# Joining two of the six partial products of a split-FP32 matmul for the last 236 tokens

## The chip, the cores and the metric

The kernel runs on one core of a Trainium2 chip. Times are device microseconds of that core. TensorE (PE) multiplies, VectorE (DVE) and ScalarE (ACT) do the elementwise work, SyncE (SP) issues the loads from HBM. TensorE's clock is granted at one of two levels, 1.2 or 2.4 GHz; the profile gives it as a share of the higher one.

## The reference

A two-layer decoder trunk on 520 tokens (512 of a prompt, 8 single decode steps), width 1024. Each layer is an FFN, a mixer of three head groups, and a second FFN, each between two RMS norms:

```python
def swiglu(x, wg, wu, wd):
    return (jax.nn.silu(x @ wg) * (x @ wu)) @ wd
...
        h = h + 0.5 * rms_norm(swiglu(rms_norm(h, nr[0]), p['ffn_gate'][0], p['ffn_up'][0], p['ffn_down'][0]), nr[1])
        m, st = token_mix(rms_norm(h, nr[2]), pos0, None if past_fn is None else past_fn(l), p)
        h = h + rms_norm(m, nr[3])
        h = h + 0.5 * rms_norm(swiglu(rms_norm(h, nr[4]), p['ffn_gate'][1], p['ffn_up'][1], p['ffn_down'][1]), nr[5])
```

`token_mix` projects the 1024 inputs to 22 tiles of 128 columns (`w_in`), runs attention, a convolution and a recurrent mixer on them, and projects back (`w_out`). The FFN's inner width is 2816, 22 tiles of 128.

## The kernel before

All activations stand transposed: a tile is 128 features by 520 tokens. Weights come from HBM in units of 128 output features by 8 input chunks (`UK = 8`; a down projection's 22 chunks are units of 8, 8 and 6). Every FP32 matmul is made of three FP32R products, each with a cycle per column: a weight unit `nat` is split by ScalarE into a rounded high part `wH` (`act_unit`, L539) and by VectorE into the rest `wL` (`dve_unit`, L543); inputs are split likewise into `xnH`/`xnL` (FFN and mixer input) and `actH`/`actL` (FFN inner tiles). The product is wH·xH + wH·xL + wL·xH, summed in PSUM.

A PSUM bank holds 512 FP32 columns, so the 520 tokens are two halves of 260 in two banks (`pair(b)`), and an input chunk costs six products. `pe_unit` (L546) issues them for most of the program; `pe_products` (L325) issues three of one half, in `pe_entry` and at the ends of the projections. Each product loads its own weights.

The order of the work is written out by hand for each engine, with semaphores between them:

- `pe_entry` (L367): while VectorE and ScalarE make the first half of the new residual and its split tile by tile, TensorE works on the first three units of the next projection in that half; then the second half. `act_h_root` (L409) gives the root of the mean square, `dve_recip` (L464) its reciprocal, and only then the fourth unit runs.
- FFN: 44 units, gate and up in turn, `unit_done` counting them. A chunk is one gate and one up unit. `dve_ffn`: VectorE multiplies the gate result by `rstd` (L630), splits the weights of the next chunk's two units, multiplies the up result (L636), takes the product with the Silu (L640) and the low part of the result (L644). `act_ffn`: ScalarE splits the next two units, computes Silu (L615), rounds the product to `actH` (L618). The first two chunks are written out, the others are a loop. The weights of the fifth unit are split by VectorE in the second chunk, behind all of the first.
- Down projection: 8 output tiles. `act_out` copies each tile out of PSUM (L697) and squares it (L698), VectorE sums the squares (L682). The last tile is made in halves (`pe_out_end`).
- Mixer: 22 input tiles by `dve_project` (L970), then its three groups, then the output projection of 8 tiles from `mH`/`mL`.

A weight slot (there are four) is loaded again as soon as `unit_done` frees it.

Of the kernel before, what the change touches and what calls it, by code (L numbers as in the profile page):

```python
# [24 lines left out]
P = 128  # L25
DEPTH, D, SEQ, DEC = 2, 1024, 512, 8
TOK = SEQ + DEC
HALF = TOK // 2
# [30 lines left out]
def constants():  # L59
# [75 lines left out]
    "ml_ready nat_full0 nat_full1 nat_full2 nat_full3 nm_ready norms_in o_mm o_out o_used odroot om_ready "  # L135
    "osq_ready oss_ready ot_ready p_exp p_used page_in pe_in pool_stage pool_step pt_a pt_d pt_ready pv_ready "
# [4 lines left out]
    "y_masked y_mm y_out y_st y_t z_ready z_used zb_ready "  # L141
# [36 lines left out]
def trunk(nc, a, o):  # L178
    es = ExitStack()
    with es:  # L180
# [5 lines left out]
        def S(name):  # L186
            return sems[name]
# [40 lines left out]
        xnH = over("xnH", at_x, 0, [P, KC, TOK], F32R)  # L228
        xnL = over("xnL", at_x, KC * TOK, [P, KC, TOK], F32R)
# [3 lines left out]
        actH = over("actH", at_a, 0, [P, FC, TOK], F32R)  # L233
        actL = over("actL", at_a, FC * TOK, [P, FC, TOK], F32R)
# [21 lines left out]
        f_v = fT[:, :].rearrange("p (c t) -> p c t", t=TOK)  # L256
        proj = mix[:, :].rearrange("p (c t) -> p c t", t=TOK)
# [6 lines left out]
        def halves(v):  # L264
            return v.rearrange("p (h n) -> p h n", h=2)

        def pair(b):

            return ps[:, b:b + 2, 0:HALF]

# [18 lines left out]
        def mm_tokens(pe, bank, w, x, first, last):  # L289

            for h in range(2):
                ins = pe.matmul(ps[:, bank + h, 0:HALF], w, x[:, h * HALF:(h + 1) * HALF], start=first, stop=last)  # L292
            return ins


        def half(h):
            return slice(h * HALF, (h + 1) * HALF)
# [51 lines left out]
        def pe_out_sums(pe, e, h):  # L349
# [2262 lines left out]
```

## Time and profile before

| | us |
|---|---|
| median of three runs | 2693.18 (2692.99 to 2696.13) |
| profiled execution: span, first to last instruction | 2687.8 |
| TensorE busy in the span | 2556.4 (95%), 22567 matmuls |
| VectorE busy | 1415.2 (53%) |
| ScalarE busy | 845.8 (31%) |

The page tells of the profiled execution only its span; the times of the runs include what lies around it. The mean granted clock of the span is 0.960. A matmul's record begins when the one before it has streamed, and records overlap, so what a matmul costs is read from start to start.

### The profile page before, as it was taken

How to read it: one execution, taken by the hardware profiler on the slowest of the kernel's cores; microseconds unless marked ns; L12 is line 12 of the kernel's file. 1: busy time of each engine (PE TensorE's matmuls, PEld its weight loads, DVE VectorE, ACT ScalarE, POOL GpSimd, SP SyncE). 2: the span in 40 equal slices, each digit the busy share in tenths (PEclk: the TensorE clock that was granted, in tenths of full speed). 3: DMA queues.
4: the chain of work that ended last, by engine and by line, in shares of the span. 5: the costliest groups of instructions: out<-in, count | busy, mean ns of one | idle time of the engine just before them, and what ended most of it. 6: DMA issues, size and time to landing. Idle time of an engine off the chain costs nothing.

```text
span 2687.8 us, 52677 instructions
## 1 busy us (share of the span) xinstructions
PE 2556.4 (95%) x22567; PEld 2429.7 (90%) x22567; DVE 1415.2 (53%) x2057; ACT 845.8 (31%) x1514; POOL 55.9 (2%) x56
## 2 busy tenths in 40 slices
PE   7999999998989989999989999999999998999998
PEld 5999998997768889999989999989877787999997
DVE  3444325865776664442264442278577766544423
ACT  4222224234421342222242222231444213322222
POOL 0000000010010000000000000000100000000000
PEclk9999999997889999999999999999969899999998
DMA  3332334412020222333323333343300202223332
GB/s 105 89 93 86 91 93 100 106 46 85 1 63 15 76 63 87 93 94 87 90 69 94 92 88 92 90 117 79 103 8 20 57 24 63 87 86 93 90 94 68
DMA packets 406367, 206.86 MB, mean 77 GB/s; under 512 B 51604, under 2 KB 403646, under 8 KB 406128
## 3 DMA queue, kind: packets, MB, share of 16 engines
q1 hardware_dynamic: 406208, 204.55, 26.9%
q8 instruction: 123, 2.02, 0.3%
q14 instruction: 36, 0.29, 0.0%
HBM read 197.86 MB, written 11.30 MB: 78 GB/s over the span
## 4 chain that ended last, share of the span: by engine, by line
PE 86%; DVE 9%; ACT 3%; issue 1%; DMA 0%; POOL 0%; SPq 0%; DVEq 0%; ACTq 0%; POOLq 0%
PE ps L555 21%; PE ps L558 20%; PE ps L556 20%; PE ps L1437 3%; PE ps L329 2%; PE ps L292 2%; PE ps L1415 2%; PE ps L1398 2%; PE ps L330 2%; PE ps L331 2%; PE ps L365 1%; PE ps L1313 1%; PE ps L1967 1%; DVE rstd L464 1%; PE ps L2042 1%
## 5 line engine op out<-in xcount | busy, mean ns | idle before, releaser
L555 PE MATMUL ps<-xnH,wH 128*128 128x260 f32 x3232 | 845.5, 283 | 8.3 <-DVE wL L543 4.9
L556 PE MATMUL ps<-xnL,wH 128*128 128x260 f32 x3232 | 840.7, 282 | 0.0
L558 PE MATMUL ps<-xnH,wL 128*128 128x260 f32 x3232 | 650.2, 283 | 0.0
L555 PEld LDWEIGHTS ps<-xnH,wH 128*128 128x128 f32 x3232 | 609.3, 189 | 11.8 <-ACT rstd L409 5.9
L556 PEld LDWEIGHTS ps<-xnL,wH 128*128 128x128 f32 x3232 | 607.3, 188 | 0.2
L543 DVE TENSOR_TENSOR wL<-nat,wH 128x1024 fp32r<-128x1024 f32 (+1 forms) x336 | 390.0, 1182 | 400.4 <-ACT wH L539 399.2
L558 PEld LDWEIGHTS ps<-xnH,wL 128*128 128x128 f32 x3232 | 497.5, 188 | 0.0
L539 ACT ACTIVATE wH<-nat 128x1024 fp32r<-128x1024 f32 (+1 forms) x336 | 343.2, 1024 | 414.8 <-DMA nat<-in_ffn_down 182.2
L556 PE MATMUL ps<-actL,wH 128*128 128x260 f32 x1296 | 338.7, 283 | 0.0
L555 PE MATMUL ps<-actH,wH 128*128 128x260 f32 x1296 | 338.7, 283 | 0.0
L558 PE MATMUL ps<-actH,wL 128*128 128x260 f32 x1296 | 261.0, 282 | 0.0
L556 PEld LDWEIGHTS ps<-actL,wH 128*128 128x128 f32 x1296 | 244.2, 188 | 0.0
L555 PEld LDWEIGHTS ps<-actH,wH 128*128 128x128 f32 x1296 | 243.8, 188 | 0.1
L618 ACT ACTIVATE actH<-sg 128x520 f32 (+1 forms) x88 | 56.2, 639 | 489.5 <-DVE sg L640 489.5
L558 PEld LDWEIGHTS ps<-actH,wL 128*128 128x128 f32 x1296 | 199.7, 188 | 0.0
L636 DVE TENSOR_TENSOR ps<-ps,rstd 128x520 f32<-128x520 f32 x88 | 62.2, 707 | 222.9 <-PE ps L558 222.9
L630 DVE TENSOR_TENSOR sg<-ps,rstd 128x520 f32<-128x520 f32 x88 | 61.5, 699 | 213.2 <-PE ps L558 213.0
L329 PE MATMUL ps<-xnH,wH 128*128 128x260 f32 x288 | 102.0, 354 | 22.4 <-DVE xnL L478 22.2
L1451 ACT ACTIVATE big<-ps,wks 128x31 f32<-128x31 f32 (+4 forms) x192 | 83.5, 457 | 124.1 <-DVE wks L1497 124.1
L1437 PEld LDWEIGHTS ps<-fT,wks 128*128 128x128 f32 x640 | 84.8, 213 | 25.3 <-issue 20.8
L644 DVE TENSOR_TENSOR actL<-sg,actH 128x520 f32 (+1 forms) x88 | 61.7, 701 | 79.9 <-ACT actH L618 79.9
L615 ACT ACTIVATE sg<-sg 128x520 f32<-128x520 f32 x88 | 56.2, 639 | 136.0 <-DVE sg L630 136.0
(372 smaller groups left out, 3505.0 us busy)
## 6 DMA issues: line engine op xcount, KB each, us to landing
nat<-in_ffn_gate SPq DMA_DIRECT2D x88, 512.0 KB, 3.7
nat<-in_ffn_up SPq DMA_DIRECT2D x88, 512.0 KB, 3.7
nat<-in_ffn_down SPq DMA_DIRECT2D x64, 512.0 KB, 3.6
nat<-in_w_in SPq DMA_DIRECT2D x36, 512.0 KB, 3.7
nat<-in_ffn_down SPq DMA_DIRECT2D x32, 384.0 KB, 3.2
nat<-in_w_out SPq DMA_DIRECT2D x48, 128.0 KB, 2.7
big<-in_cmp_w SPq DMA_DIRECT2D x8, 512.0 KB, 7.1
nat<-in_w_in SPq DMA_DIRECT2D x16, 256.0 KB, 3.3
```

The source lines that it names most:

```text
L329: pe.matmul(out, wH[:, slot(u), k, :], xh, start=first, stop=False)
L539: act.activation(wH[:, slot(u), 0:nk, :], nat[:, slot(u), 0:nk, :], ACT.Copy).then_inc(S("hi_ready"), 1)
L543: dve.tensor_tensor(wL[:, slot(u), 0:nk, :], nat[:, slot(u), 0:nk, :], wH[:, slot(u), 0:nk, :].bitcast(F32), ALU.subtract).then_inc(S("lo_ ...
L555: pe.matmul(out, wH[:, slot(u), k, :], x[:, t], start=first and k == 0, stop=False)
L556: pe.matmul(out, wH[:, slot(u), k, :], xl[:, k0 + k, t], start=False, stop=False)
L558: ins = pe.matmul(ps[:, bank + h, 0:HALF], wL[:, slot(u), k, :], x[:, half(h)], start=False, stop=last and k == nk - 1)
L615: act.activation(sg[:, c, :], sg[:, c, :], ACT.Silu).then_inc(S("sg_ready"), 1)
L630: dve.tensor_tensor(halves(sg[:, c, :]), pair(4 * c), halves(rstd[:, :]), ALU.mult)\
L636: dve.tensor_tensor(pair(4 * c + 2), pair(4 * c + 2), halves(rstd[:, :]), ALU.mult)\
L644: dve.tensor_tensor(lo, sg[:, c:c + 1, :], hi.bitcast(F32), ALU.subtract).then_inc(S("gu_used"), 1)
L1437: ins = pe.matmul(ps[:, 6 + k % 2, h * HD:(h + 1) * HD], PT[0:kk, u % 2, g, c + n * P:c + (n + 1) * P], v[:, g * HD:(g + 1) * HD], start=n ...
L1451: ins = act.activation(prob[:, u % 2, g, c:c + nk], ps[:, 2 * (u % 2) + g, c:c + nk], ACT.Exp, scale=SCALE, bias=negm[:, n:n + 1], accum_o ...
```

## The change

The tokens are cut at 284 instead of 260: `side(b, 0)` is the last 284 columns of one bank, `side(b, 1)` the first 236 of the next, so that `pair(b)` is one run of 520. The high and low input parts are now one array (`xn`, `acts`), and for the 236 later tokens one product of 472 columns takes wH with both, the low part's result landing in a second piece of the same bank (`rest(b)`). `pe_joined` issues it and the product with wL, in place of three.

The second piece is added later. In the FFN's gate and up tiles and the mixer's first five tiles ScalarE copies it to SBUF (`act_part`, into `spare`, a part of `fT`), and VectorE adds it to the first piece in PSUM (`dve_part`) ahead of the multiply. In the down projection VectorE adds it from PSUM to the tile that ScalarE copied out (`f_joined`), and the square is then taken from SBUF. The mixer tiles from the sixth on, the output projection and the last tile of each down projection keep six products a chunk. In an entry the first three units' earlier tokens keep their three products, and their later tokens get the joined two. Semaphores of three early loads are merged to make room for the new ones.

```diff
-HALF = TOK // 2
+SPLIT = 284
+LATE = TOK - SPLIT
...
-        xnH = over("xnH", at_x, 0, [P, KC, TOK], F32R)
-        xnL = over("xnL", at_x, KC * TOK, [P, KC, TOK], F32R)
+        xn = over("xn", at_x, 0, [P, 2, KC, TOK], F32R)
+        xnH, xnL = xn[:, 0], xn[:, 1]
...
+        spare = fT[:, 0:2 * LATE].rearrange("p (s n) -> p s n", s=2)
...
-            return ps[:, b:b + 2, 0:HALF]
+            return flat[:, (b + 1) * 512 - SPLIT:(b + 1) * 512 + LATE]
+
+        def side(b, h):
+
+            return ps[:, b + 1, 0:LATE] if h else ps[:, b, 512 - SPLIT:512]
+
+        def rest(b):
+
+            return ps[:, b + 1, LATE:2 * LATE]
...
-            return slice(h * HALF, (h + 1) * HALF)
+            return slice(SPLIT, TOK) if h else slice(0, SPLIT)
...
-        def pe_products(pe, u, k, bank, h, xh, xl, kx, first, last):
-
-            out, t = ps[:, bank + h, 0:HALF], half(h)
-            xh, xl = (xh[kx] if xh is mH else xh[:, kx, :])[:, t], xl[:, kx, t]
+        def pe_products(pe, u, k, bank, h, x, kx, first, last):
+
+            out, t = side(bank, h), half(h)
+            xh, xl = (v[:, t] for v in ((mH[kx], mL[:, kx, :]) if x is mL else (x[:, 0, kx, :], x[:, 1, kx, :])))
             pe.matmul(out, wH[:, slot(u), k, :], xh, start=first, stop=False)
             pe.matmul(out, wH[:, slot(u), k, :], xl, start=False, stop=False)
             return pe.matmul(out, wL[:, slot(u), k, :], xh, start=False, stop=last)
+
+        def pe_joined(pe, u, k, bank, x, kx, first, last):
+
+            t = half(1)
+            both = ps[:, bank + 1, 0:2 * LATE].rearrange("p (s n) -> p s n", s=2)
+            pe.matmul(both, wH[:, slot(u), k, :], x[:, :, kx, t], start=first, stop=False)
+            return pe.matmul(side(bank, 1), wL[:, slot(u), k, :], x[:, 0, kx, t], start=False, stop=last)
...
-                        ins = pe_products(pe, u0 + i, k, 2 * i, h, xnH, xnL, k, k == 0, k == KC - 1)
-                        if h and k == KC - 1:
-                            ins.then_inc(S("unit_done"), 1)
+                        if h == 0:
+                            pe_products(pe, u0 + i, k, 2 * i, 0, xn, k, k == 0, k == KC - 1)
+                        else:
+                            ins = pe_joined(pe, u0 + i, k, 2 * i, xn, k, k == 0, k == KC - 1)
+                            if k == KC - 1:
+                                ins.then_inc(S("unit_done"), 1)
...
-        def pe_unit(pe, u, bank, xh, xl, k0=0, nk=UK, first=True, last=True, j=None, wait_x=None):
+        def pe_unit(pe, u, bank, x, k0=0, nk=UK, first=True, last=True, j=None, wait_x=None, joined=True):
 
             pe.wait_ge(S("lo_ready"), count(u + 1, j))
             for k in range(nk):
                 if wait_x is not None:
                     pe.wait_ge(S(wait_x), at(wait_x, k + 1))
-                for h in range(2):
-                    out, t = ps[:, bank + h, 0:HALF], half(h)
-                    x = xh[k0 + k] if xh is mH else xh[:, k0 + k, :]
-                    pe.matmul(out, wH[:, slot(u), k, :], x[:, t], start=first and k == 0, stop=False)
-                    pe.matmul(out, wH[:, slot(u), k, :], xl[:, k0 + k, t], start=False, stop=False)
-                for h in range(2):
-                    ins = pe.matmul(ps[:, bank + h, 0:HALF], wL[:, slot(u), k, :], x[:, half(h)], start=False,
-                                    stop=last and k == nk - 1)
+                start, stop = first and k == 0, last and k == nk - 1
+                pe_products(pe, u, k, bank, 0, x, k0 + k, start, stop)
+                if joined:
+                    ins = pe_joined(pe, u, k, bank, x, k0 + k, start, stop)
+                else:
+                    ins = pe_products(pe, u, k, bank, 1, x, k0 + k, start, stop)
             ins.then_inc(S("unit_done"), 1)
...
+        def joins(f, n, j):
+
+            n += 2 * FC * (2 * lay[0] + f) + JOINED * (lay[0] + f)
+            return n if j is None else j * 4 + n
+
+        def act_part(act, x, bank):
+            act.activation(spare[:, x % 2, :], rest(bank), ACT.Copy).then_inc(S("part_out"), 1)
+
+        def dve_part(dve, x, bank, n):
+
+            dve.wait_ge(S("part_out"), n)
+            dve.tensor_tensor(side(bank, 1), side(bank, 1), spare[:, x % 2, :], ALU.add).then_inc(S("part_added"), 1)
+            dve.wait_ge(S("part_added"), n)
 
         def act_ffn(act, f):
 
             def chunk(c, j=None):
-                if c or j is not None:
-                    for n in range(2):
-                        act_unit(act, U_UP[f] + 2 * c + n + 2, j=j)
+                ahead = c or j is not None
+                if ahead:
+                    act_unit(act, U_UP[f] + 2 * c + 2, j=j)
+                act.wait_ge(S("unit_done"), count(U_UP[f] + 2 * c + 1, j))
+                act_part(act, 0, 4 * c)
+                if ahead:
+                    act_unit(act, U_UP[f] + 2 * c + 3, j=j)
                 act.wait_ge(S("gr_ready"), chunks(f, c + 1, j))
                 act.activation(sg[:, c, :], sg[:, c, :], ACT.Silu).then_inc(S("sg_ready"), 1)
+                act.wait_ge(S("unit_done"), count(U_UP[f] + 2 * c + 2, j))
+                act_part(act, 1, 4 * c + 2)
                 act.wait_ge(S("gm_ready"), chunks(f, c + 1, j))
                 dst = actH[:, c:c + 1, :] if j is None else actH[:, bass.ds(j * 2 + c, 1), :]
...
-                dve.wait_ge(S("unit_done"), count(U_UP[f] + 2 * c + 1, j))
-                dve.tensor_tensor(halves(sg[:, c, :]), pair(4 * c), halves(rstd[:, :]), ALU.mult)\
-                    .then_inc(S("gr_ready"), 1)
+                dve_part(dve, 0, 4 * c, joins(f, 2 * c + 1, j))
+                dve.tensor_tensor(sg[:, c, :], pair(4 * c), rstd[:, :], ALU.mult).then_inc(S("gr_ready"), 1)
                 if c or j is not None:
                     for n in range(2):
                         dve_unit(dve, U_UP[f] + 2 * c + n + 2, j=j)
-                dve.wait_ge(S("unit_done"), count(U_UP[f] + 2 * c + 2, j))
-                dve.tensor_tensor(pair(4 * c + 2), pair(4 * c + 2), halves(rstd[:, :]), ALU.mult)\
-                    .then_inc(S("ur_ready"), 1)
+                dve_part(dve, 1, 4 * c + 2, joins(f, 2 * c + 2, j))
+                dve.tensor_tensor(pair(4 * c + 2), pair(4 * c + 2), rstd[:, :], ALU.mult).then_inc(S("ur_ready"), 1)
...
+                pe_unit(pe, u, 2 * (m % 2), acts, k0, nk, k0 == 0, k0 + nk == FC, joined=m < KC - 1)
...
+                if m < KC - 1:
+                    dve.wait_ge(S("f_out"), outs_before(e) + m + 1)
+                    dve.tensor_tensor(f_v[:, m, half(1)], f_v[:, m, half(1)], rest(2 * (m % 2)), ALU.add)\
+                        .then_inc(S("f_joined"), 1)
...
-                act.activation(halves(f_v[:, m, :]), pair(2 * (m % 2)), ACT.Copy).then_inc(S("f_out"), 1)
-                act.activation(halves(sq[:, m % 2, :]), pair(2 * (m % 2)), ACT.Square).then_inc(S("fq_ready"), 1)
+                act.activation(f_v[:, m, :], pair(2 * (m % 2)), ACT.Copy).then_inc(S("f_out"), 1)
+                act.wait_ge(S("f_joined"), (KC - 1) * (2 * lay[0] + f) + m + 1)
+                act.activation(sq[:, m % 2, :], f_v[:, m, :], ACT.Square).then_inc(S("fq_ready"), 1)
...
+        JOINED = 5
+
+        def tile_bank(c):
+
+            return 2 * c if c < 4 else 2 * (c % 2)
...
-            for c in range(2, NPROJ):
-                if c + 2 < NPROJ:
+            for c in range(NPROJ):
+                if 2 <= c < NPROJ - 2:
                     act_unit(act, U_IN + c + 2)
+                if c < JOINED:
+                    act.wait_ge(S("unit_done"), count(U_IN + c + 1, None))
+                    if c >= 2:
+                        act.wait_ge(S("part_added"), joins(1, c - 1 - JOINED, None))
+                    act_part(act, c, tile_bank(c))
...
-            dve.wait_ge(S("unit_done"), count(U_IN + c + 1, None))
-            dve.tensor_tensor(halves(proj[:, c, :]), pair(2 * c if c < 4 else 2 * (c % 2)), halves(rstd[:, :]), ALU.mult)\
+            if c < JOINED:
+                dve_part(dve, c, tile_bank(c), joins(1, c + 1 - JOINED, None))
+            else:
+                dve.wait_ge(S("unit_done"), count(U_IN + c + 1, None))
+            dve.tensor_tensor(proj[:, c, :], pair(tile_bank(c)), rstd[:, :], ALU.mult)\
```

TensorE in `pe_unit` at the FFN's start, the first two input chunks of the fourth unit, before and then after (ps is PSUM):

```order
L555 MATMUL ps<-xnH,wH 128x260 [waits lo_ready,hroot]
L556 MATMUL ps<-xnL,wH 128x260
L555 MATMUL ps<-xnH,wH 128x260
L556 MATMUL ps<-xnL,wH 128x260
L558 MATMUL ps<-xnH,wL 128x260 x2
L555 MATMUL ps<-xnH,wH 128x260
L556 MATMUL ps<-xnL,wH 128x260
L555 MATMUL ps<-xnH,wH 128x260
L556 MATMUL ps<-xnL,wH 128x260
L558 MATMUL ps<-xnH,wL 128x260 x2
```

```order
L338 MATMUL ps<-xn,wH 128x284 [waits lo_ready,hroot]
L339 MATMUL ps<-xn,wH 128x284
L340 MATMUL ps<-xn,wL 128x284
L346 MATMUL ps<-xn,wH 128x472
L347 MATMUL ps<-xn,wL 128x236
L338 MATMUL ps<-xn,wH 128x284
L339 MATMUL ps<-xn,wH 128x284
L340 MATMUL ps<-xn,wL 128x284
L346 MATMUL ps<-xn,wH 128x472
L347 MATMUL ps<-xn,wL 128x236
```

Two of the chunk's products on the second half's tokens become one, and the wL product of the first half moves ahead of it.

VectorE at the start of an FFN, from the second reciprocal to the split of the fifth and sixth unit, before and after (fT holds the spare pieces):

```order
L464 RECIPROCAL rstd<-rstd 128x260 [waits hroot,recip]
L630 TENSOR_TENSOR sg<-ps,rstd 128x520 [waits unit_done,recip]
L636 TENSOR_TENSOR ps<-ps,rstd 128x2x260 [waits unit_done]
L640 TENSOR_TENSOR sg<-sg,ps 128x520 [waits sg_ready,ur_ready]
L644 TENSOR_TENSOR actL<-sg,actH 128x520 [waits ah_ready]
L630 TENSOR_TENSOR sg<-ps,rstd 128x520 [waits unit_done]
L543 TENSOR_TENSOR wL<-nat,wH 128x1024 [waits hi_ready] x2
L636 TENSOR_TENSOR ps<-ps,rstd 128x2x260 [waits unit_done]
```

```order
L483 RECIPROCAL rstd<-rstd 128x236 [waits hroot,recip]
L636 TENSOR_TENSOR ps<-ps,fT 128x236 [waits part_out,recip]
L667 TENSOR_TENSOR sg<-ps,rstd 128x520 [waits part_added]
L636 TENSOR_TENSOR ps<-ps,fT 128x236 [waits part_out]
L672 TENSOR_TENSOR ps<-ps,rstd 128x520 [waits part_added]
L675 TENSOR_TENSOR sg<-sg,ps 128x520 [waits sg_ready,ur_ready]
L678 TENSOR_TENSOR acts<-sg,acts 128x520 [waits ah_ready]
L636 TENSOR_TENSOR ps<-ps,fT 128x236 [waits part_out]
L667 TENSOR_TENSOR sg<-ps,rstd 128x520 [waits part_added]
L562 TENSOR_TENSOR wL<-nat,wH 128x1024 [waits hi_ready] x2
L636 TENSOR_TENSOR ps<-ps,fT 128x236 [waits part_out]
```

Three adds stand ahead of the split that was behind one chunk's work and a multiply, each waiting for a copy by ScalarE.

ScalarE in the same place, from the square ahead of the root on, before (seven operations) and after (eleven):

```order
L431 ACTIVATE sq<-hT 128x260 [waits hs_used]
L409 ACTIVATE rstd<-ps,cst 128x260 [waits hs_used]
L615 ACT_TABLE_LOAD
L615 ACTIVATE sg<-sg 128x520 [waits gr_ready]
L618 ACTIVATE actH<-sg 128x520 [waits gm_ready]
L539 ACTIVATE wH<-nat 128x1024 [waits nat_full0]
L539 ACTIVATE wH<-nat 128x1024 [waits nat_full1]
```

```order
L450 ACTIVATE sq<-hT 128x236 [waits hs_used]
L428 ACTIVATE rstd<-ps,cst 128x236 [waits hs_used]
L631 ACTIVATE fT<-ps 128x236 [waits unit_done]
L650 ACT_TABLE_LOAD
L650 ACTIVATE sg<-sg 128x520 [waits gr_ready]
L631 ACTIVATE fT<-ps 128x236 [waits unit_done]
L655 ACTIVATE acts<-sg 128x520 [waits gm_ready]
L558 ACTIVATE wH<-nat 128x1024 [waits nat_full0]
L631 ACTIVATE fT<-ps 128x236 [waits unit_done]
L558 ACTIVATE wH<-nat 128x1024 [waits nat_full1]
L650 ACTIVATE sg<-sg 128x520 [waits gr_ready]
```

The second copy stands behind the first Silu, the third between the splits of the fifth and the sixth unit.

## Rows read from the trace of the kernel before

**Rows 1.** The page: the span; busy time, share of the span and instructions of an engine.
```profile
span 2687.8 us, 52677 instructions
...
PE 2556.4 (95%) x22567; PEld 2429.7 (90%) x22567; DVE 1415.2 (53%) x2057; ACT 845.8 (31%) x1514; POOL 55.9 (2%) x56
```

**Rows 2.** Window 65.9 to 311 us: length, busy PE, PEld, DVE, ACT, POOL; granted clock; DMA.
```profile
65.90:311.00 245.10, 245.10 (x2045) 245.10 (x2046) 107.81 (x127) 69.15 (x84) 0.00 (x0) 1.00 0.31 91
```

**Rows 3.** Groups by line on TensorE: count, then us busy and mean ns of one.
```profile
L555 PE MATMUL ps<-xnH,wH 128*128 128x260 f32 x3232 | 845.5, 283 | 8.3 <-DVE wL L543 4.9 <-ACT rstd L409 3.4
...
L292 PE MATMUL ps<-big,cst 128*128 128x260 f32 x32 | 7.7, 382 | 0.0
...
L1301 PE MATMUL ps<-cst,big 128*128 128x128 f32 x32 | 3.8, 273 | 0.0
```

**Rows 4.** Timeline before an idle stretch: start us, length us, engine (PEld loads weights), line.
```profile
936.16 0.28 PE L330 MATMUL ps<-mL,wH 128*128 128x260 f32 x1
936.17 0.19 PEld L331 LDWEIGHTS ps<-mHc,wL 128*128 128x128 f32 x1
936.29 0.28 PE L331 MATMUL ps<-mHc,wL 128*128 128x260 f32 x1
...
937.54 0.71 PE L353 MATMUL ps<-rstd,cst 128*128 128x260 f32 x2 [0.97 <-DVE rstd L682]
```

**Rows 5.** Timeline of products of 64 columns in plain F32, at full clock.
```profile
749.27 1.50 PE L1437 MATMUL ps<-fT,wks 128*128 128x64 f32 x12
749.33 1.31 PEld L1437 LDWEIGHTS ps<-fT,wks 128*128 128x128 f32 x11
```

**Rows 6.** Waits of TensorE over the span: total us, times, longest.
```profile
PE ps L329 <- DVE xnL L478: 22.2, 16, 3.7
...
PE ps L555 <- DVE wL L543: 4.9, 4, 1.2
```

**Rows 7.** Timeline of TensorE at the first FFN's start: fourth and fifth unit.
```profile
58.60 0.39 PE L555 MATMUL ps<-xnH,wH 128*128 128x260 f32 x1 [0.57 <-ACT rstd L409]
...
65.85 0.39 PE L555 MATMUL ps<-xnH,wH 128*128 128x260 f32 x1 [1.24 <-DVE wL L543]
```

**Rows 8.** Timeline of VectorE, then ScalarE, in the same place.
```profile
60.48 0.70 DVE L630 TENSOR_TENSOR sg<-ps,rstd 128x520 f32<-128x520 f32 x1
61.09 0.70 DVE L636 TENSOR_TENSOR ps<-ps,rstd 128x520 f32<-128x520 f32 x1
61.95 0.70 DVE L640 TENSOR_TENSOR sg<-sg,ps 128x520 f32<-128x520 f32 x1 [0.16 <-ACT sg L615]
...
64.58 2.35 DVE L543 TENSOR_TENSOR wL<-nat,wH 128x1024 fp32r<-128x1024 f32 x2
...
61.21 0.64 ACT L615 ACTIVATE sg<-sg 128x520 f32<-128x520 f32 x1 [1.35 <-DVE sg L630]
62.68 0.64 ACT L618 ACTIVATE actH<-sg 128x520 fp32r<-128x520 f32 x1 [0.83 <-DVE sg L640]
63.22 1.99 ACT L539 ACTIVATE wH<-nat 128x1024 fp32r<-128x1024 f32 x2
```

**Rows 9.** Groups by line on ScalarE and VectorE.
```profile
L404 ACT ACTIVATE fT<-ps 128x260 f32<-128x260 f32 x8 | 3.0, 380 | 11.5 <-PE ps L331 11.5
...
L464 DVE RECIPROCAL rstd<-rstd 128x260 f32<-128x260 f32 x24 | 42.6, 1774 | 27.0 <-ACT rstd L409 27.0
...
L1494 DVE TENSOR_TENSOR ps<-ps,cst 128x256 f32<-128x256 f32 x32 | 13.8, 432 | 6.6 <-PE ps L1398 6.0
```

**Rows 10.** TensorE behind two longer idle stretches, and the windows behind them.
```profile
427.14 0.71 PE L356 MATMUL ps<-sq,cst 128*128 128x260 f32 x2 [2.46 <-ACT sq L405]
...
944.84 1.67 PE L356 MATMUL ps<-sq,cst 128*128 128x260 f32 x3 [4.19 <-ACT sq L396]
...
428.30:431.80 3.50, 3.50 (x17) 3.31 (x16) 1.78 (x6) 1.29 (x4) 0.00 (x0) 0.51 0.21 62
...
944.84:950.60 5.76, 5.76 (x20) 5.18 (x21) 3.12 (x8) 2.01 (x6) 0.00 (x0) 0.50 0.00 0
```

More of the change, by code:

```diff
@@ L291, in mm_tokens @@
             for h in range(2):
-                ins = pe.matmul(ps[:, bank + h, 0:HALF], w, x[:, h * HALF:(h + 1) * HALF], start=first, stop=last)
+                ins = pe.matmul(side(bank, h), w, x[:, half(h)], start=first, stop=last)
             return ins
         def half(h):
-            return slice(h * HALF, (h + 1) * HALF)
+            return slice(SPLIT, TOK) if h else slice(0, SPLIT)
         ENDS = 3 * DEPTH
@@ L364, in pe_h_sums @@
                 pe.wait_ge(S("froot"), 2 * (e - 1) + h + 1)
-            pe.matmul(ps[:, 6 + h, 0:HALF], ones, sq[:, k % 2, half(h)], start=k == 0, stop=k == KC - 1)\
+            pe.matmul(side(6, h), ones, sq[:, k % 2, half(h)], start=k == 0, stop=k == KC - 1)\
                 .then_inc(S("hs_used"), 1)
@@ L886, in pe_project @@
                 pe.wait_ge(S("p_used"), at("p_used", c - 1 if c >= 6 else c - 3))
-                pe_unit(pe, U_IN + c, 2 * (c % 2), xnH, xnL)
+                pe_unit(pe, U_IN + c, 2 * (c % 2), xn, joined=c < JOINED)
                 if c == 17:
@@ L1126, in dve_conv_centre @@
             for t in range(2):
-                ins = dve.scalar_tensor_tensor(out=halves(cT[:, t, :]), in0=pair(4), scalar=-1 / 256,
-                                               in1=halves(cT[:, t, :]), op0=ALU.mult, op1=ALU.add)
+                ins = dve.scalar_tensor_tensor(out=cT[:, t, :], in0=pair(4), scalar=-1 / 256,
+                                               in1=cT[:, t, :], op0=ALU.mult, op1=ALU.add)
             link(ins)
@@ L1857, in pe_lora @@
                 for h in range(2):
-                    ins = pe.matmul(ps[:, 2 + 4 * (x % 2) + h, 0:HALF], lora[r0:r1, m * P:(m + 1) * P],
-                                    xm[r0:r1, 6, h * HALF:(h + 1) * HALF], start=True, stop=True)
+                    ins = pe.matmul(side(2 + 4 * (x % 2), h), lora[r0:r1, m * P:(m + 1) * P],
+                                    xm[r0:r1, 6, half(h)], start=True, stop=True)
                 ins.then_inc(S("lora_mm"), 1)
@@ L2288, in dve_rw_out @@
             for m in range(2):
-                ins = dve.scalar_tensor_tensor(out=halves(oT[:, m, :]), in0=pair(2 * m), scalar=-1 / HD,
-                                               in1=halves(oT[:, m, :]), op0=ALU.mult, op1=ALU.add)
+                ins = dve.scalar_tensor_tensor(out=oT[:, m, :], in0=pair(2 * m), scalar=-1 / HD,
+                                               in1=oT[:, m, :], op0=ALU.mult, op1=ALU.add)
             link(ins)
@@ L2407, in dve_wout_add @@
             if h is None:
-                v, p = halves(f_v[:, m, :]), pair(b)
+                v, p = f_v[:, m, :], pair(b)
             else:
-                v, p = f_v[:, m, half(h)], ps[:, b + h, 0:HALF]
+                v, p = f_v[:, m, half(h)], side(b, h)
             dve.tensor_tensor(v, v, p, ALU.add).then_inc(S("fb_out"), 1)
```

72 lines of the change are left out of this document (34 added, 38 removed).

## The prediction

> **What bounds the kernel now.** I read first the busy times [rows 1]: TensorE is busy for 95% of the span, VectorE for 53%, ScalarE for 31%. So the question is what one matmul costs, and where TensorE waits. The window of the first FFN's loop [rows 2] has no idle time on TensorE: 245.10 us for 2045 matmuls, 119.9 ns each, at the full granted clock (2.4 GHz). There 260 columns at one a cycle would be 108.3 ns, so each product pays 11.6 ns beyond its columns, and one input chunk (six products) costs 6 x 119.9 = 719.4 ns.
>
> The change keeps the columns: 3 x 284 + 472 + 236 = 1560 = 6 x 260. What it can save on TensorE is therefore what a product costs beyond its columns, and the whole forecast hangs on what these 11.6 ns are. Three readings are open: a fixed price of each product, a price of each column, or a floor under a pair of weight load and product.
>
> The rows speak on the floor. A matmul's record lasts its streaming plus a constant: plain F32 products take two cycles a column, and their records of 128 and 260 columns last 273 and 382 ns [rows 3], less 106.7 and 216.7 that is 166 and 165. The FP32R product of 260 columns lasts 283 ns [rows 3], so it streams for 117, not 108. If it only waited for its weights, the last product before an idle stretch would tell: its record is the same 0.28 us although no load follows it [rows 4]. And a load starts within 0.01 us of the product before it [rows 4], as it does where the stream is the limit; where the load is the limit, with 64 columns, the loads are a pace of (1.31 - 0.19) / 10 = 112 ns apart, and start 0.06 us behind the products [rows 5]. So 112 ns is the floor that I use for a load, and the 117 ns is the stream's own. Rows of plain F32 (166 and 165) have an extra that does not grow with the columns, so I take the 11.6 ns as fixed.
>
> **TensorE, term by term.** A joined chunk becomes three products of 284 columns (118.3 + 11.6 = 129.9 ns each), one of 472 (196.7 + 11.6 = 208.3) and one of 236 (98.3 + 11.6 = 109.9, under the load's 112): 389.7 + 208.3 + 112 = 710.0 ns, 9.4 less than now. Joined are 44 units x 8 chunks in four FFN passes (1408), 7 output tiles x 22 chunks in four down projections (616) and 5 tiles x 8 in two mixers (80): 2104 chunks, and as many matmuls fewer (22567 - 2104 = 20463). The fourth unit of each FFN, 32 chunks, ends in a wait (below), where its gain is lost: 2072 x 9.4 ns = **-19.5 us**. Bounds: the 236-column product at 110 to 118 ns (a load beside a full-rate stream has no row), -24 to -7; the two runs of the 472 columns' input, which no row shows, 0 to +5 ns, up to +10 us, taken as 0, since the nearest rows, one run each, show nothing of the kind.
>
> The other chunks keep six products, now split 284/236: 17 mixer tiles x 8 and 8 output-projection tiles x 8 in two layers, and the last tile's 22 in four down projections, 272 + 128 + 88 = 488. Each costs 389.7 + 3 x 112 = 725.7, 6.3 more: **+3.1 us**.
>
> The Trainium skill, "TensorE: Matmul & The Clock Gate", section on the back-to-back issue gap, gives columns / 2.4 + 2.5 ns for a warm product, and under LDWEIGHTS 128 / 1.2 = 106.7 ns for a load. By that 260 columns would be 110.8 ns, and [rows 2] shows 119.9: the rule does not hold for these products. Followed all the same, an estimate from it has 665 ns before and 3 x 120.8 + 199.2 + 106.7 = 668 after, no gain at all from the joining.
>
> **The start of each FFN.** This is where the added copies and adds are not hidden. Today TensorE waits twice there [rows 7]: 0.57 us for the root, then 1.24 us for the weights of the fifth unit, whose split VectorE reaches only after the first chunk of the FFN is through [rows 8]. From the fourth unit's start at 58.60, right behind the root, to the fifth unit's at 65.85 it is 7.25 us. Now each gate or up result takes a ScalarE copy of 236 columns (260 take 0.36 to 0.39 us, [rows 9]; 0.34) and a VectorE add (256 columns in PSUM take 0.43, [rows 9]; 0.40) ahead of the multiply, and the second copy stands behind the Silu. I walk the chain anew, with 0.16 us between an operation and one on its result and 0.03 to 0.10 from engine to engine as in [rows 8]: reciprocal of 236 columns (260 take 1.77, [rows 9]) to 60.28 us, add to 60.68, gate multiply to 61.54, Silu to 62.25, copy to 62.6, add to 63.05, up multiply to 63.9, product to 64.8, copy to actH to 65.5; then ScalarE first splits the fifth unit (one of the two in 1.99 us) and then copies the third result, to 66.7; add to 67.15, gate multiply to 68.0, and the VectorE split starts at 67.9 instead of 64.58. The fifth unit starts at 69.2: +3.3 us, in four passes **+13.4 us**. Below it cannot go to nothing: the add stands in the chain three times. Bounds 10 to 16.
>
> TensorE then idles from 64.4 to 69.2 us, 4.8 us. The clock: where TensorE idled 2.46 and 4.19 us, the clock stood at half (1.2 GHz) for 3.5 us behind the first and 5.8 us behind the second [rows 10]; behind today's 1.24 us it stayed full [rows 2, 7]. Half of 3.5 us is lost: 1.7 us, four times **+6.8 us** (0 to 4 x 2.9 = 11.6).
>
> Inside the loop the same copies and adds are hidden. VectorE works 107.81 of 245.10 us there and ScalarE 69.15 [rows 2]. Behind a finished gate unit VectorE now needs copy, add, multiply and split, 0.4 + 0.5 + 0.8 + 1.2 = 2.9 us, before the unit after the next has its weights, and TensorE is 5.7 us in the up unit; PSUM banks come back two chunks later. What is queued behind ScalarE's new waits is the split of the unit after that, due 11 us later. In the down projection the add stands between copy and square: about 1.2 us later, with a whole tile (15.8 us) of room. The mixer's fifth unit, whose split the same copies and adds put off, does not wait for it today (the four waits in [rows 6] are the FFNs'), and I count nothing there.
>
> **Halves of 284 and 236.** In the entries VectorE feeds TensorE in the first half (22.2 us of waits for xnL in all, [rows 6]): 24 columns more at 1.02 ns (520 columns less 256, (0.70 - 0.43) / 264, [rows 8, 9]) in three operations x eight tiles is 0.6 us, with a longer reciprocal 0.8; the second half, where TensorE is the limit, gives nothing back. Six entries: 0 to 4.1 us, taken as **+3**, since the first half also waits on ring buffers. The unjoined end of each down projection does 14 chunks of the wide half and 8 of the narrow one ahead of its first sum: 0.42 - 0.19 = 0.2 us, **+1** in four.
>
> **The sum.** -19.5 + 3.1 + 13.4 + 6.8 + 3 + 1 = **+7.8 us**. The profiled execution's span is 2687.8 us [rows 1]; the median of the runs, 2693.18, lies 5.4 above it, and I leave these as they are: 2687.8 + 7.8 + 5.4 = **2701.0 us**. With the bounds of its terms this case reaches from 2691 to 2713.
>
> **Rivals.**
> Floor: a pair costs at least 119.9 ns, and a longer stream its columns + 2.3 (F32's 128 columns in [rows 3] leave room for no more). Then 3 x 120.6 + 199 + 119.9 = 680.7 ns, -38.7 x 2072 = -80.2, and +2.1 x 488 = +1; with the start's 13.4 + 6.8 and 3, **2637 us**, faster. It decides from about 20 ns per chunk on, where the start is paid. For it: the pace hardly differs over the kernel. Against it: 0.28 us for the last product [rows 4] and the loads' early starts.
> Per column: the stream runs at 117 / 260 = 0.45 ns a column, + 2.9. Then 3 x 130.7 + 215.3 + 112 = 719.4: no gain; 488 x 8.7 = +4.2; with 13.4 + 6.8 + 4 **2722 us**. For it: the 117 ns itself; no row has an FP32R product of another width.
> Short product: under 260 columns the FP32R product could fall to the plain rate, 2 cycles a column, and the joining would not do what it says: 199 ns for 236 columns, +87 ns x (2104 + 3 x 488), about **3010 us**. No row shows it.
> Hidden start: the chain ahead of the fifth unit overlaps after all: 2701 - 20 = **2681 us**. The order of the two engines speaks against it.
>
> **Chances.** A difference under 0.2% (5.4 us) is about what a measurement cannot tell from none: 2687.8 to 2698.6. Fixed price 0.35, of it 0.12 within and 0.23 slower; per column 0.22, slower; floor 0.32, faster; hidden start 0.06, faster; short product 0.05, slower. Faster 0.38, same 0.12, slower 0.50. The range takes in the floor and the per-column case with some of their own width, 2632 to 2726, and leaves out the short product and the outer ends, about 1 in 10. The likeliest case's own range is 2691 to 2713.
>
> **What would show it.** The start-to-start times in a joined chunk: 130, 130, 130, 208 and 112 ns for the fixed price; 121, 121, 121, 199, 120 for the floor. The gap ahead of each fifth unit: about 4.8 us, with half clock behind it. No idle time of TensorE inside the FFN and down loops. I am wrong if a loop window comes to 681 or 719 ns a chunk, or if the gap at the FFN's start stays near 1.2 us.

## The result

The changed kernel takes 2713.53 us (median of 4 runs, 2709.87 to 2717.48); the kernel before took 2693.09 beside it (4 runs, 2691.46 to 2696.13). The ratio is 1.0078, 95% interval 1.0064 to 1.0093: slower, by 20 us. The forecast was 2701.0, range 2632 to 2726. The sign and the range held; the mechanism that I thought likeliest did not, as the pieces below show.

From the page of the changed kernel, against [rows 1]:

```profile
span 2708.1 us, 49123 instructions
...
PE 2556.4 (94%) x20463; PEld 2372.4 (88%) x20463; DVE 1502.4 (55%) x2271; ACT 906.7 (33%) x1700; POOL 55.8 (2%) x56
```

TensorE does the 20463 products that were forecast, 2104 fewer, and is busy for the same 2556.4 us. So the products that went saved nothing on balance. Its waits, against [rows 6]:

```profile
PE ps L338 <- DVE wL L562: 15.7, 4, 3.9
```

The four waits for the fifth unit's weights grew from 4.9 to 15.7 us. Here is the chain of the first one, VectorE, then ScalarE, then TensorE (start us, length us, line), against [rows 7, 8]:

```profile
60.79 0.41 DVE L636 TENSOR_TENSOR ps<-ps,fT 128x236 f32<-128x236 f32 x1
61.24 0.70 DVE L667 TENSOR_TENSOR sg<-ps,rstd 128x520 f32<-128x520 f32 x1
62.90 0.41 DVE L636 TENSOR_TENSOR ps<-ps,fT 128x236 f32<-128x236 f32 x1 [0.96 <-ACT fT L631]
...
66.68 0.41 DVE L636 TENSOR_TENSOR ps<-ps,fT 128x236 f32<-128x236 f32 x1 [0.50 <-ACT fT L631]
67.13 0.70 DVE L667 TENSOR_TENSOR sg<-ps,rstd 128x520 f32<-128x520 f32 x1
67.75 2.35 DVE L562 TENSOR_TENSOR wL<-nat,wH 128x1024 fp32r<-128x1024 f32 x2
```

```profile
61.97 0.64 ACT L650 ACTIVATE sg<-sg 128x520 f32<-128x520 f32 x1 [1.39 <-DVE sg L667]
62.52 0.35 ACT L631 ACTIVATE fT<-ps 128x236 f32<-128x236 f32 x1
...
65.36 1.04 ACT L558 ACTIVATE wH<-nat 128x1024 fp32r<-128x1024 f32 x1
66.30 0.35 ACT L631 ACTIVATE fT<-ps 128x236 f32<-128x236 f32 x1
...
69.02 0.40 PE L338 MATMUL ps<-xn,wH 128*128 128x284 f32 x1 [3.93 <-DVE wL L562]
```

VectorE waits 0.96 us for the second copy, which stands behind the Silu, and 0.50 for the third, which stands behind the split: the order of the two engines is as forecast, and the split of the fifth unit starts at 67.75 us, 8.7 behind the fourth unit's start at 59.08 (forecast 9.3: 67.9 less 58.60). Two windows behind such a wait, in the first and the second FFN pass (length, busy PE, granted clock, DMA share, GB/s):

```profile
69.00:72.60 3.60, 3.58 (x16) 0.63 0.00 0
989.90:993.50 3.60, 3.60 (x14) 0.50 0.02 5
```

The clock falls to half there, as forecast; behind the 1.24 us of before it had stayed full [rows 2, 7].

Last, one chunk of a down projection at full clock:

```profile
340.19 0.30 PE L338 MATMUL ps<-acts,wH 128*128 128x284 f32 x1
340.33 0.29 PE L339 MATMUL ps<-acts,wH 128*128 128x284 f32 x1
340.46 0.29 PE L340 MATMUL ps<-acts,wL 128*128 128x284 f32 x1
340.59 0.37 PE L346 MATMUL ps<-acts,wH 128*128 128x472 f32 x1
340.80 0.27 PE L347 MATMUL ps<-acts,wL 128*128 128x236 f32 x1
340.91 0.30 PE L338 MATMUL ps<-acts,wH 128*128 128x284 f32 x1
```

From start to start 0.72 us, the same as six products of 260 columns. The mean over the stretch is 134.4, 131.7, 130.9, 214.7 and 108.2 ns, 719.9 in all; in the FFN's loop it is 721.65 (each from one start to the same start dozens of chunks later). Before it was 719.5 and 719.2. The joining saved nothing. The same by count, a window of the FFN's loop before and after (length by count, times the products of a chunk; a product at an edge makes it up to 1 ns low):

```profile
76.00:294.00 218.00, 218.00 (x1821) 1.00 0.31 91
76.00:300.00 224.00, 224.00 (x1553) 1.00 0.31 91
```

Six of the first are 718 ns, five of the second 721.

**Where the 20.3 us of span are**, stretch by stretch of the two profiled executions (from the start of one landmark product to the next): from the fourth unit's start to the end of each FFN's up part +5.04, +5.77, +5.01 and +5.76, 21.6 in all; the four down projections +1.5; the mixers' input tiles +1.9; the six entries, the start and the end +1.1; the output projections +0.2; the middle of the two mixers, -5.95. No work was added or taken there, but for the wider cut of the last four input tiles, 0.3 us each time. So that last one is scatter: the middle of the first mixer (end of the eighteenth input tile to first output product) took 336.9 us in the kernel before, 331.9 in the changed one, and 340.3, 337.5 and 345.4 in three kernels below that don't touch it either. A stretch that moves by 13.5 us between executions can hide such differences in the total, so the experiments are read from their stretches first.

### The profile page after: what moved, and what is told of

Read it like the earlier page. It is cut to its first block, busy times and chain, and to the rows that moved or that the text cites. A ratio compares the mean times of both kernels' runs of the same rounds, so it can differ in the third digit from the quotient of the medians.

```text
span 2708.1 us, 49123 instructions
## 1 busy us (share of the span) xinstructions
PE 2556.4 (94%) x20463; PEld 2372.4 (88%) x20463; DVE 1502.4 (55%) x2271; ACT 906.7 (33%) x1700; POOL 55.8 (2%) x56
## 4 chain that ended last, share of the span: by engine, by line
PE 85%; DVE 10%; ACT 3%; issue 1%; DMA 1%; POOL 0%; SPq 0%; DVEq 0%; ACTq 0%; POOLq 0%
PE ps L346 17%; PE ps L338 14%; PE ps L340 14%; PE ps L339 14%; PE ps L347 8%; PE ps L1488 2%; PE ps L301 2%; PE ps L1466 2%; PE ps L1449 1%; PE ps L381 1%; PE ps L1364 1%; PE ps L2018 1%; DVE rstd L483 1%; PE ps L2093 1%; ACT big L1502 1%
## 5 line engine op out<-in xcount | busy, mean ns | idle before, releaser
L338 PE MATMUL ps<-xn,wH 128*128 128x284 f32 x2032 | 614.4, 302 | 39.3 <-DVE xn L497 20.1
L340 PE MATMUL ps<-xn,wL 128*128 128x284 f32 x2032 | 598.3, 294 | 0.0
L339 PE MATMUL ps<-xn,wH 128*128 128x284 f32 x2032 | 597.7, 294 | 0.0
L346 PE MATMUL ps<-xn,wH 128*128 128x472 f32 x1488 | 562.1, 381 | 2.9 <-DVE xn L497 2.5
L338 PEld LDWEIGHTS ps<-xn,wH 128*128 128x128 f32 x2032 | 389.4, 192 | 88.8 <-DVE xn L497 24.8
L347 PE MATMUL ps<-xn,wL 128*128 128x236 f32 x1488 | 405.8, 273 | 0.0
L339 PEld LDWEIGHTS ps<-xn,wH 128*128 128x128 f32 x2032 | 394.4, 194 | 1.8
L340 PEld LDWEIGHTS ps<-xn,wL 128*128 128x128 f32 x2032 | 390.0, 192 | 0.0
L346 PEld LDWEIGHTS ps<-xn,wH 128*128 128x128 f32 x1488 | 281.6, 189 | 14.0 <-DVE xn L497 10.6
L347 PEld LDWEIGHTS ps<-xn,wL 128*128 128x128 f32 x1488 | 281.8, 189 | 0.0
L338 PE MATMUL ps<-acts,wH 128*128 128x284 f32 (+1 forms) x792 | 234.0, 295 | 0.0
L346 PE MATMUL ps<-acts,wH 128*128 128x472 f32 x616 | 232.1, 377 | 0.0
L339 PE MATMUL ps<-acts,wH 128*128 128x284 f32 (+1 forms) x792 | 231.1, 292 | 0.0
L340 PE MATMUL ps<-acts,wL 128*128 128x284 f32 (+1 forms) x792 | 230.7, 291 | 0.0
L631 ACT ACTIVATE fT<-ps 128x236 f32<-128x236 f32 x186 | 67.9, 366 | 435.5 <-PE ps L347 435.5
L338 PEld LDWEIGHTS ps<-acts,wH 128*128 128x128 f32 x792 | 148.9, 188 | 16.9
L339 PEld LDWEIGHTS ps<-acts,wH 128*128 128x128 f32 x792 | 150.9, 191 | 0.2
```

The source lines that it names most:

```text
L346: pe.matmul(both, wH[:, slot(u), k, :], x[:, :, kx, t], start=first, stop=False)
L347: return pe.matmul(side(bank, 1), wL[:, slot(u), k, :], x[:, 0, kx, t], start=False, stop=last)
L631: act.activation(spare[:, x % 2, :], rest(bank), ACT.Copy).then_inc(S("part_out"), 1)
```

## The experiments

Two questions: is it the chain at the FFN's start that costs the 5 us a pass, and what is the price of an FP32R product, if not 11.6 ns beyond its columns?

**The start of the FFN.** In the changed kernel the fifth unit's split is taken out of the chain. The lines below are cut down to what is new in the first chunk; its second copy and the fifth unit's split leave their old places, and the loop's chunks keep their order:

```diff
 # ScalarE, first chunk of an FFN
                 act_part(act, 0, 4 * c)
+                act.wait_ge(S("unit_done"), count(U_UP[f] + 2 * c + 2, j))
+                act_part(act, 1, 4 * c + 2)
+                act_unit(act, U_UP[f] + 4)
                 act.wait_ge(S("gr_ready"), chunks(f, c + 1, j))
...
 # VectorE
                 dve_part(dve, 1, 4 * c + 2, joins(f, 2 * c + 2, j))
+                dve_unit(dve, U_UP[f] + 4)
...
 # TensorE
-                    pe.wait_ge(S("gu_used"), chunks(f, c - 1, j))
+                    pe.wait_ge(S("gm_ready"), chunks(f, c - 1, j))
```

> The changed kernel, with the fifth unit's split taken out of the first chunk's chain: in an FFN's first chunk ScalarE copies both pieces first, then splits the fifth unit, then does the Silu; VectorE splits the unit right behind the up add; TensorE's second chunk pair waits for the product with the Silu, not for the low part behind it. Theory start chain (copy, add, multiply hold back the fifth unit's split, and the half clock behind the wait is its child): the gap ahead of each fifth unit falls from 3.93 us to under 0.5, the half clock behind it is gone, 4 x (3.6 + 1.7) = 21 us less than the changed kernel, about 2692 us. Rival (the FFN's extra 5 to 6 us is products slowed in the loop by the added reads and writes of PSUM): the gap goes, but the loop's chunks stay longer by the same, 4 x 2.7 = 11 us less at most, about 2702. Rival (another wait takes its place, the PSUM banks or the loads): gap of 2 us or more, about 2705.

Measured: 2686.07 us (10 runs), ratio to the kernel before 0.9978 (0.9961 to 0.9996). VectorE, then ScalarE, then TensorE in the same place:

```profile
61.59 0.40 DVE L636 TENSOR_TENSOR ps<-ps,fT 128x236 f32<-128x236 f32 x1
62.04 1.23 DVE L562 TENSOR_TENSOR wL<-nat,wH 128x1024 fp32r<-128x1024 f32 x1
63.18 0.70 DVE L680 TENSOR_TENSOR ps<-ps,rstd 128x520 f32<-128x520 f32 x1
63.99 0.70 DVE L683 TENSOR_TENSOR sg<-sg,ps 128x520 f32<-128x520 f32 x1
```

```profile
60.88 1.06 ACT L558 ACTIVATE wH<-nat 128x1024 fp32r<-128x1024 f32 x1 [1.60 <-DMA nat<-in_ffn_gate]
...
64.56 0.27 PE L347 MATMUL ps<-xn,wL 128*128 128x236 f32 x1
64.82 0.40 PE L338 MATMUL ps<-xn,wH 128*128 128x284 f32 x1
```

The split is done at 63.27 us, 1.3 before the last product of the fourth unit starts. TensorE has no idle time in place of the 3.93 us: the fifth unit starts 0.26 us behind the fourth's last product, where such a product takes 0.11, and just behind the product with the Silu, which it now waits for and which ends at 64.69. The clock behind it stays full (length; busy PE, PEld, DVE, ACT, POOL; granted clock; DMA share, GB/s):

```profile
64.70:68.20 3.50, 3.50 (x25) 3.29 (x24) 2.78 (x5) 2.74 (x5) 0.00 (x0) 1.00 0.49 147
```

The up part, from the fourth unit's start, takes 237.2 us: 5.5 to 6.2 less than in the changed kernel in every pass, 23.4 in all where 21 was forecast, though the loop's chunks stay at 721.65 ns. Of it 7.5 us lie behind the fifth unit's start (1.5 to 2.3 in a pass), which is what the half clock cost. So the chain and the clock behind it are the FFN's loss; for the rival of products slowed in the loop at most 2.5 ns a chunk are left, 0.8 us a pass.

The same in the kernel before, where the wait was 1.24 us:

```diff
 # ScalarE, first chunk, behind the Silu
+                    act_unit(act, U_UP[f] + 4)
 # VectorE, first chunk, behind the product with the Silu
+                    dve_unit(dve, U_UP[f] + 4)
 # TensorE
-                    pe.wait_ge(S("gu_used"), chunks(f, c - 1, j))
+                    pe.wait_ge(S("gm_ready"), chunks(f, c - 1, j))
```

> The kernel before, with the fifth unit's split taken forward in the same way (ScalarE splits it right behind the first Silu, VectorE ahead of the first low part, TensorE waits for the product with the Silu). Theory start chain: the gap of 1.24 us ahead of each fifth unit goes, 4 x 1.2 = 4.9 us less, about 2688 us. Rival (the first unit waits for its loads or its PSUM banks anyway): within 0.1% of 2693 us.

Measured: 2681.12 us, ratio 0.9961 (0.9941 to 0.998). The end of the fourth unit and the start of the fifth:

```profile
63.46 0.40 PE L558 MATMUL ps<-xnH,wL 128*128 128x260 f32 x2
63.69 0.28 PE L555 MATMUL ps<-xnH,wH 128*128 128x260 f32 x1
```

The wait is gone, and nothing took its place. The up part takes 236.14 us in every pass in place of 237.62: 1.48 x 4 = 5.9 us. The rest of the 11 I put down to the scatter named above; 5.9 lies within the interval.

**The price of a product.** First the cut alone, with nothing joined, copied or added:

```diff
-def pe_unit(pe, u, bank, x, ..., joined=True):
+def pe_unit(pe, u, bank, x, ..., joined=False):
...
```

The lines left out put `pe_products` in place of `pe_joined` in the entry and take out the copies, the adds and their waits.

> The changed kernel's cut at 284 and 236 columns and its layout in PSUM, but no product joined: six products a chunk everywhere, no copies, no adds. Theory per column (a product costs 0.45 ns a column and next to nothing else): a chunk stays at 719 ns, 2693 to 2698 us with the entries. Theory fixed price as I forecast it (11.6 ns beyond the columns, 112 ns floor under the 236): 725.7 ns a chunk, 2592 chunks x 6.3 = +16, about 2709 us. The few unjoined chunks of the changed kernel's trace (131 + 132 + 131 and 109 + 110 + 112) already read 725.

Measured: 2710.52 us, ratio 1.0067 (1.0041 to 1.0093). A chunk takes 727.5 ns in the FFN's loop and 725.3 in the down projection, as the fixed price had it, 8.3 and 5.8 more than with two halves of 260. In the FFN's loop by count:

```profile
76.00:297.00 221.00, 221.00 (x1825) 1.00 0.31 90
```

And the same code with the old halves, to tell the widths from the layout:

```diff
-SPLIT = 284
+SPLIT = 260
```

> The same as the kernel that has only the split, cut at 260 and 260: the changed kernel's order of products, contiguous layout in PSUM and merged semaphores, with the old halves. If a chunk's price hangs on the widths (two halves of 260 cheaper than 284 and 236), it is back at 719 ns and the time at 2693 us. If it hangs on the layout (a first half that starts at column 252 or 228 of its bank), a chunk stays at 725 ns and the time at about 2709 us.

Measured: 2683.32 us, ratio 0.9978 (0.9959 to 0.9996); 717.5 and 720.0 ns a chunk.

```profile
76.00:294.00 218.00, 218.00 (x1826) 1.00 0.31 91
```

The layout costs nothing; the widths do. So far the fixed price looked right for the uneven cut, yet joining at that cut took only 5 to 6 ns off a chunk, where the fixed price has 15.7. Widths far from 260 decide. The joined kernel cut at 392 and 128 columns:

```diff
-SPLIT = 284
+SPLIT = 392
```

> The changed kernel cut at 392 and 128 columns, joined products of 256: three widths that no kernel so far has, to read the price of an FP32R product against its columns at full clock. So far 236, 260, 284 and 472 columns took 108 to 112, 119.9, 131 to 134 and 214.7 ns. Theory per column (0.45 ns a column and about 2 ns): 392 -> 178 to 180, 256 -> 117 to 118, 128 -> 60, or the load's own floor of about 112 if there is one. Theory fixed price (columns at 2.4 GHz + 11.6): 392 -> 174.9, 256 -> 118.3, 128 -> 65 or the floor. A cliff under 256 columns: 128 -> over 200. With 179, 117.5 and a floor of 112 for 128 a joined chunk is 766 ns, about 100 us more than the changed kernel.

Measured: 2884.7 us (one run, 2690.13 before), 767.5 and 765.6 ns a chunk. TensorE's products and weight loads in the FFN's loop:

```profile
100.44 0.22 PE L347 MATMUL ps<-xn,wL 128*128 128x128 f32 x1
100.45 0.19 PEld L338 LDWEIGHTS ps<-xn,wH 128*128 128x128 f32 x1
100.51 0.40 PE L338 MATMUL ps<-xn,wH 128*128 128x392 f32 x1
100.56 0.19 PEld L339 LDWEIGHTS ps<-xn,wH 128*128 128x128 f32 x1
100.74 0.34 PE L339 MATMUL ps<-xn,wH 128*128 128x392 f32 x1
100.74 0.19 PEld L340 LDWEIGHTS ps<-xn,wL 128*128 128x128 f32 x1
100.91 0.34 PE L340 MATMUL ps<-xn,wL 128*128 128x392 f32 x1
```

The 128 columns take 59.4 ns from start to start, the 392 columns 177.8, the 256 columns 118. Between them that is 0.449 ns a column and 2 ns more: the per-column price. The fixed one would be 65 and 174.9, and there is no cliff under 256 columns. The load's floor is there as well: behind the short product the next load starts 0.05 us late, 0.11 behind the load before it, and the first product of 392 takes 232 ns instead of 178.

The joined kernel cut at 264 and 256 (without the early split, whatever the run's label says):

```diff
-SPLIT = 284
+SPLIT = 264
```

> The changed kernel cut at 264 and 256 columns, joined products of 512, nothing else changed. Theory per column: 3 x 121.5 + 232.5 + 117.5 = 714.5 ns a chunk, 5 to 7 less than at 284 (719.9 and 721.65), 2104 chunks: 12 us less than the changed kernel, about 2700 us. Rival (the join itself costs about what a product saves, whatever the cut): 719 to 721 ns, 2710 us. The start of each FFN keeps its gap of about 4 us, with a piece of 256 columns to copy and add.

Measured: 2701.73 us (one run, 2690.13 before), 715.0 and 714.2 ns a chunk: 121.3, 121.3, 122.3, 231.7 and 117.2 in the down projection. In the FFN's loop by count:

```profile
76.00:297.00 221.00, 221.00 (x1547) 1.00 0.32 92
```

This is the per-column case to a nanosecond (the fixed price has 224.9 for the 512). The gap at the FFN's start is 4.15 to 4.19 us. At this cut the joining does save, 4.2 to 5.3 ns a chunk against the kernel before, 2.5 to 5.8 against the new layout with halves of 260 and nothing joined.

Why then not at 284? My answer was the floor of the weight load under the 236 columns, and I tested it with a narrow half just above that floor:

```diff
-SPLIT = 284
+SPLIT = 272
```

> The changed kernel cut at 272 and 248 columns, joined products of 496, nothing else changed. At 284 a joined chunk is 719.9 ns, at 264 it is 714.2 (down projections). Theory floor under the weight load (a product of 236 columns streams in 108.4 ns, its successor's weights need about 112, and the rest is paid by the next product, 134 ns in place of 131.5): 248 columns stream in 114 and lie above the floor, so the chunk is already at 713.5 to 715 ns and the product behind it takes as long as the other two of 272 columns (125). Rival (the price grows with how uneven the cut is): 272 lies 40% of the way from 264 to 284, 716.5 ns, and the product behind the 248 columns stays the longest of the three. The total is about 2700 us by the floor, 2704 by the rival.

Measured: 2708.88 us (one run, 2676.73 before), 720.0 ns a chunk in the FFN's loop and 716.6 in the down projection.

```profile
76.00:300.00 224.00, 224.00 (x1558) 1.00 0.31 91
```

The floor's forecast, 713.5 to 715, fell. That does not clear the floor at 284, though. The weight loads of the FFN's loop, first at 284, then at 272 columns (count, us busy, mean ns of one):

```profile
L339 PEld LDWEIGHTS ps<-xn,wH 128*128 128x128 f32 x310 | 59.4, 192 | 0.0
L340 PEld LDWEIGHTS ps<-xn,wL 128*128 128x128 f32 x311 | 58.6, 188 | 0.0
```

```profile
L339 PEld LDWEIGHTS ps<-xn,wH 128*128 128x128 f32 x312 | 58.9, 189 | 0.0
L340 PEld LDWEIGHTS ps<-xn,wL 128*128 128x128 f32 x311 | 58.4, 188 | 0.0
```

Behind the 236 columns no load starts late (2 to 4 ns behind the product, as everywhere, against 52 ns in the kernel with 128 columns). But the load that follows comes 108 ns behind the one before it and lasts 3 to 4 ns longer than the others, and the first product of 284 takes 134.4 and 134.9 ns where the other two take 131 to 132. Behind 248 columns load and product are about 1 ns longer. So some 3 of the 5.7 to 6.7 ns by which a joined chunk at 284 is dearer than at 264 are the load's floor. The unjoined kernel at 284 pays it three times a chunk: the loads that follow one another by 108 to 115 ns last 190 to 191 ns, the others 188 to 189.

The rest stays open: 2.4 and 5.0 ns at 272 over 264, and about 3 at 284. The rival, a price that grows with the unevenness, orders these three cuts rightly and had 716.5 for 272, but the most uneven one speaks against it: at 392 and 128 the chunk takes 765.6 and 767.5 ns, and the columns with the floor had 766. Each place in a unit's 48 products has its own price, nearly the same in every unit (114 to 126 ns for the 260 columns of the kernel before, mostly within 1 ns), so it isn't chance, but no view shows what it hangs on.

**Both findings together**: the cut at 264 and the early split.

> Both findings together: cut at 264 and 256 columns (joined products of 512), and the fifth unit's split taken out of the first chunk's chain as in the kernel after_early. If a product costs 3.5 ns + 0.446 ns a column with a floor of about 112 ns for its weight load, a joined chunk stays at 714.5 ns in place of 719.4, 2104 chunks x 4.9 = 10 us less than before, and the gap of 1.24 us ahead of each fifth unit is gone, 5 us less, the added copies and adds costing 1 or 2 in entries and tails: 13 to 15 us under the kernel before, a ratio of about 0.995. Rival (the longer first chunk gives the gain back in a later wait): a ratio over 0.998.

Measured: 2674.44 us (8 runs), ratio 0.9941 (0.9918 to 0.9965). Windows of the FFN's loop and of a down projection:

```profile
76.00:292.00 216.00, 216.00 (x1512) 1.00 0.32 92
330.00:400.00 70.00, 70.00 (x492) 1.00 0.31 91
```

Five products a chunk: 714 ns and 711 by these counts, which take in a product at each edge; 715.0 and 714.2 from start to start. An up part takes 235.15 us (before 237.62), a down projection 123.85 (124.67). It beats both kernels: 14 us under the one before by the medians of the same chip, against which the changed kernel stood at 1.0078. Beside it the kernel before with the early split alone:

> The kernel before with the early split once more, beside the kernel above: if the join at 264 and 256 is worth 5 ns a chunk, this one stands 8 to 10 us above it, at a ratio of 0.998 to the kernel before; if it is worth nothing, both have the same ratio.

Measured: 2682.7 us, ratio 0.9974 (0.9957 to 0.9991). The two differ by 8.3 us, as the 4 to 5 ns of 2104 chunks have it.

## Why the prediction came out as it did

- **The price of a product: wrong**, and it carried the forecast. "I take the 11.6 ns as fixed" is the step that failed. What I called the stream's own 117 ns was the clue: it is 0.45 ns a column, as the rival "per column" read it, and the constant is about 2 ns, not 11.6. The rows of plain F32 that I argued from (166 and 165 beyond the stream, [rows 3]) run at two cycles a column, 0.83 ns, and so could not show a limit at 0.45. From this the joined chunk was forecast at 710.0 ns and came to 721.65 and 719.9; the term of -19.5 us is +3.6 (2.5 ns x 1376 chunks, 0.4 x 616).
- **The floor rival: wrong.** 236 columns start their successor after 108 ns, 128 after 59; the load's floor lies near 112 ns, where I had it from [rows 5], and not at 119.9.
- **The per-column rival: right in its mechanism.** Its rule, 0.45 ns a column and 2.9 ns, with 112 ns as the least under a load, gives every cut above to within 3.5 ns: 719.4 ns a chunk joined at 284 (measured 721.65 and 719.9), 728.1 unjoined at 284 (727.5 and 725.3), 716.5 joined at 272 (720.0 and 716.6) and at 264 (715.0 and 714.2), 768.0 at 392 (767.5 and 765.6). Its total of 2722 was too high, by the terms of the start and by the mixers' -5.95.
- **Unjoined chunks: right.** Forecast +6.3 ns each, measured 5.8 to 8.3 in the kernel with the cut alone; the mixers' tiles carry +1.9 us. The 112 ns under the products of 236 columns make it, in the forecast and in the trace; it does not tell the fixed price from the price per column, which had +8.7.
- **The start of each FFN: right, 20% too long.** From the fourth unit's start to the fifth's it is 9.94 us where it was 7.25: +2.69, forecast +3.3, 10.8 us in place of 13.4. The idle time is 3.93 us, not 4.8; the steps of the walk were some 0.05 us too long each, with the order right throughout.
- **The half clock: right.** 21.6 us of the up parts, less 10.8 for the gaps and 0.8 a pass for the loop, leave 7.6; forecast 6.8. With the gap gone it is gone, and what lies behind the fifth unit's start is 7.5 us shorter.
- **Cover inside the loops: right.** TensorE has no idle time there in any kernel above. What the added work costs is at most the 2.5 ns a chunk by which the FFN's loop is dearer, and the cut alone, without that work, is dearer still.
- **Entries, start and end**: forecast +4, measured about +1.

So the forecast's +7.8 was too good by the joining's 23.1 us; the gap gave back 2.6, the entries and ends 2.9, the scatter of the mixers 5.95, the clock took 0.8 more: 7.8 + 23.1 - 2.6 - 2.9 - 5.95 + 0.8 = 20.3, the difference of the two spans. That the time fell into the range is owed to the rivals, which the range was made to reach, and the likeliest case failed by the sign set for it, a loop window at 719 ns a chunk. That case's own range was also too narrow: the bounds of its terms, added up, reach from 2683 to 2732 us and not from 2691 to 2713.

The Trainium skill, "TensorE: Matmul & The Clock Gate", section on the back-to-back issue gap, has columns / 2.4 + 2.5 ns for the gap of a warm product that stands alone: 55.8 ns for 128 columns and 215.8 for 512. These products take 59.4 and 231.8. The constant fits, the slope does not: it is 0.449 ns a column here in place of 0.417.

## What to carry to other kernels

Before joining products to save a price per product, get a second width: one run at another cut tells the constant from the slope, and one width cannot. Keep the narrow piece's product longer than the 112 ns of a weight load. Where a chain of small operations feeds the next weights, look at the first pass of a loop apart from its steady state, since what is hidden later is bare there; and there move the step that the matmuls wait for ahead of the steps that merely come first in the code. That move was worth 0.3 to 0.4% in the kernel before and 1% in the changed one; with the even cut it makes 0.6% under the kernel before.

## What the runs showed of the hardware

- At the full granted clock an FP32R product pays 0.449 ns a column (128 to 512 columns: 59.4, 108, 118, 119.9, 121.3, 131.7, 177.8, 214.7, 231.7 ns for 128, 236, 256, 260, 264, 284, 392, 472, 512), 8% more than a cycle of 2.4 GHz. The slope is that of 128, 256 and 392 columns; the others lie within 2.5 ns of it. At half clock 260 columns took 217 ns, a cycle each and nothing more. So the cycle per column of the kernel's description holds at half clock, and what the product pays beyond it at full clock was not found.
- Behind a product of 128 columns the following weight load comes 112 ns after the load before it; the shortfall appears one product later in the records (232 ns for 392 columns). Behind 236 columns, which stream in 108 ns, it starts on time and lasts 191 to 192 ns in place of 188.
- Six products of 284 and 236 columns cost 5 to 10 ns a chunk more than six of 260 (725.3 and 727.5 against 720.0 and 717.5 in the same code); three loads, each 2 to 3 ns longer behind the narrow products, account for most of it.
